# An encoder block on one core: four runs of projection pieces, four output-weight buffers, one nested expert loop

**Profiler page.** How to read it: one execution, slowest core, us unless ns; L and a number is a source line. 1 busy time by engine, 2 the same in 40 slices (tenths; PEclk the granted TensorE clock), 3 DMA queues, 4 the chain that set the end, 5 groups by cost and what they waited for, 6 DMA issues and landing times.

```text
span 1808.8 us, 23911 instructions
## 1 busy us (share of the span) xinstructions
PE 1573.7 (87%) x8440; PEld 946.8 (52%) x8441; DVE 846.9 (47%) x1981; ACT 504.7 (28%) x1011; POOL 206.9 (11%) x372
## 2 busy tenths in 40 slices
PE   6989999999999999989799578898969989696693
PEld 3554578898897666667688432333323323232231
DVE  6887877877796777856565611111101111010013
ACT  4335421122225767742312111111101111010012
POOL 1110000000001210000000022222212222221121
PEclk9999999999999999999999788999989999898896
DMA  9651023321110002025661689868892588868955
GB/s 356 222 185 60 24 86 101 94 59 47 47 47 24 25 2 82 1 82 183 199 215 70 259 334 370 343 229 297 312 359 56 172 300 319 337 220 324 405 206 192
DMA packets 122316, 327.68 MB, mean 181 GB/s; under 512 B 14814, under 2 KB 64006, under 8 KB 97570
## 3 DMA queue, kind: packets, MB, share of 16 engines
q1 hardware_dynamic: 110404, 308.36, 45.9%
q0 software_dynamic: 11744, 16.82, 4.3%
HBM read 301.74 MB, written 34.39 MB: 186 GB/s over the span
## 4 chain that ended last, share of the span: by engine, by line
PE 80%; issue 8%; DVE 7%; DMA 2%; ACT 2%; SPq 1%; POOL 0%; POOLq 0%; ACTq 0%; DVEq 0%
PE ps L1457 22%; PE ps L1192 10%; PE ps L1475 9%; PE ps L1194 9%; PE ps L1193 9%; PE ps L1315 3%; PE ps L1328 3%; PE ps L1150 3%; PE ps L1340 3%; DVE arena L1771 2%; PE ps L1186 2%; DMA arena<-in_w_mod_dram 1%; PE ps L1451 1%; PE ps L1153 1%; PE ps L1466 1%
## 5 line engine op out<-in xcount | busy, mean ns | idle before, releaser
L1457 PE MATMUL ps<-arena 128*64 128x512 f32 x1632 | 400.1, 635 | 112.9 <-issue 112.2
L1457 PEld LDWEIGHTS ps<-arena 128*64 128x64 f32 x1632 | 123.4, 145 | 346.5 <-issue 339.6
L2073 DVE TENSOR_TENSOR arena<-arena,ps 128x256 f32<-128x256 f32 x51 | 21.5, 421 | 532.1 <-ACT arena L1066 532.1
L1475 PE MATMUL ps<-arena 128*64 128x512 f32 x816 | 183.8, 592 | 0.6 <-DVE arena L2089 0.6
L1716 DVE TENSOR_SCALAR_CACHE_REDUCE arena<-arena,small 128x384 bf16<-128x384 f32 (+2 forms) x192 | 169.3, 942 | 0.0
L1070 ACT ACTIVATE arena<-ps 128x256 f32<-128x256 f32 x51 | 19.5, 383 | 441.6 <-PE ps L1466 441.6
L796 POOL DMA_INDIRECT sum_rows<-arena,ones x51 | 81.5, 1598 | 531.7 <-DVE arena L2089 508.6
L1192 PE MATMUL ps<-rounded_quad,rounded_pair 128*128 128x512 f32 x352 | 138.2, 393 | 2.5 <-ACT arena L891 2.5
L1194 PE MATMUL ps<-rounded_quad,rounded_pair 128*128 128x512 f32 x352 | 137.1, 390 | 0.0
L1193 PE MATMUL ps<-rounded_quad,rounded_pair 128*128 128x512 f32 x352 | 137.1, 390 | 0.0
L1771 DVE CUSTOM_DVE_ANT_0 arena<-ps,arena 128x896 f32<-128x896 f32 (+7 forms) x128 | 91.8, 755 | 66.6 <-PE ps L1315 66.0
(11 more groups left out here) (313 smaller groups left out, 2426.3 us busy)
## 6 DMA issues: line engine op xcount, KB each, us to landing
arena<-in_w_e_up_dram SPq DMA_DIRECT2D x64, 1024.0 KB, 11.9
arena<-in_w_e_gate_dram SPq DMA_DIRECT2D x64, 1024.0 KB, 10.2
arena<-in_w_e_down_dram SPq DMA_DIRECT2D x32, 2048.0 KB, 9.3
arena<-in_w_mod_dram SPq DMA_DIRECT2D x12, 2048.0 KB, 8.7
plain_pair<-in_w_in_dram SPq DMA_DIRECT2D x30, 512.0 KB, 5.2
arena<-in_x_dram SPq DMA_DIRECT2D x16, 512.0 KB, 7.3
gate_rows<-arena SPq DMA_DIRECT2D x16, 512.0 KB, 2.8
arena<-gate_rows SPq DMA_DIRECT2D x32, 256.0 KB, 4.3
```

Source lines behind the costliest of these rows:

```text
L1457: m = pe.matmul(ps[o * TB:(o + 1) * TB, 2, 0:2 * FQ].rearrange("p (j n) -> p j n", j=2), xT[:, k % NX, k // NX * TB:(k // NX + 1) * TB], w ...
L1475: m = pe.matmul(ps[o * TB:(o + 1) * TB, 5, 0:DQ], hidT[:, k % NH_T, k // NH_T * TB:(k // NH_T + 1) * TB], w_dn[c][:, k, o * DQ:(o + 1) * D ...
```

**Old kernel.**

- median of 3 runs: 1813.42 us
- profiled execution, own time: 1810.58 us
- profiled execution, span: 1808.8 us
- TensorE busy: 1573.7 us (87%)
- VectorE busy: 846.9 us (47%)
- ScalarE busy: 504.7 us (28%)
- mean granted TensorE clock: 0.95
- chain that ended last: PE 80%, issue 8%, DVE 7%, DMA 2%, ACT 2%

**Task.**

```python
qa, ka, va, qi, ki, wi, qb, kb, vb, fb, ga, gb = _split_cols(h @ w_in)
rel = jnp.einsum('bqhd,bsd->bqhs', qi_blk, ki) * IDX_SCALE            # 8 index heads of 64
score = jnp.einsum('bqh,bqhs->bqs', wi_blk, jax.nn.relu(rel))
_, sel = lax.top_k(jnp.where(admissible, score, NEG_INF), 256)
...
ya = oa.reshape(B, S, 512) @ w_out_a
yb = ob.reshape(B, S, 512) @ w_out_b
merged = jax.nn.sigmoid(ga) * ya + jax.nn.sigmoid(gb) * yb
y = merged @ w_out
...
def expert_block(args):                                               # tokens sorted by expert
    e, toks = args
    hid = jax.nn.silu(xt[toks] @ w_e_gate[e]) * (xt[toks] @ w_e_up[e])
    return hid @ w_e_down[e]
```

**Modification.** The 32 pieces come in four runs of eight, after the score pairs 2, 9, 14 and 19, and the relu has three buffers. Two of VectorE's sums for the modulation (`mod_sums(10)` and `(11)`) move from ahead of the scores to units 5 and 19 of them; the load of the first bias rows moves behind the scores. The output weights have a ring of four. An expert's blocks from the fourth on are done in one loop of three rounds of five. Some semaphores are merged.

```diff
-MORE = 8
+MORE = 5
-PIECE_AFTER = [0, 0, 0, 0, 1, 1, 2, 2, 5, 6, 6, 7, 8, 9, 10, 10, 11, 12, 13, 13, 14, 15, 16, 16, 17, 18, 19, 19, 20, 21, 22, 22]
+PIECE_AFTER = (2, 9, 14, 19)
...
-        relu = [at(30, U), at(31, U)]
+        relu = [at(30, U), at(31, U), at(35, U)]
...
-        w_raw = [at(u, U) for u in (13, 28)]
-        w_lo = [fr(u, U) for u in (13, 28)]
-        w_hi = [fr(u, U) for u in (34, 35)]
+        w_raw = [at(u, U) for u in (13, 9, 12, 28)]
+        w_lo = [fr(u, U) for u in (13, 9, 12, 28)]
+        w_hi = [fr(u, U) for u in (14, 36, 34, 35)]
...
-            bias_rows(0)
             for j in range(2):
                 sp.wait_ge(gate_ok, 2 * j + 2)
                 gate_store(0, j)
+            sp.wait_ge(score_ok, N_IU)
+            bias_rows(0)
...
-            for u in range(2):
-                weights_o(u)
+            weights_o(0)
             for z in range(2):
                 sp.wait_ge(gate_out[z], 16 * KT)
             sp.wait_ge(lg_done, 2 * N_U)
             for u in range(4):
+                if u >= 1:
+                    weights_o(u)
                 gates_back(u)
-            for u in range(2, N_G):
-                if u >= 4:
-                    sp.wait_ge(mg_done, 2 + u - 3)
-                    gates_back(u)
-                sp.wait_ge(yab_ps, u - 1)
+            for u in range(4, N_G):
+                sp.wait_ge(yab_ps, u - 3)
                 weights_o(u)
+                sp.wait_ge(mg_done, 2 + u - 3)
+                gates_back(u)
...
             def positive(n):
                 w = WB[B0 + n // NH]
                 act.wait_ge(rel_ps, n + 1)
-                if n >= 2:
-                    act.wait_ge(score_ok, n - 1)
+                if n == 2:
+                    act.wait_ge(k_spread, TT)
+                if n >= 3:
+                    act.wait_ge(score_ok, n - 2)
...
-                    if n == 2 * PIECE_AFTER[KT * g + KT - 1] + 1 + (g > 0):
+                    if n == 2 * PIECE_AFTER[g] + 3:
                         gate_half(g)
-                if n in (24, 26):
-                    high_slot(1, (n - 24) // 2)
+                if n in (33, 35):
+                    high_slot(1, (n - 33) // 2)
...
             for k in range(SCORE_PAIRS):
                 index_scores(2 * k)
-                for i, after in enumerate(PIECE_AFTER):
-                    if after == k:
-                        piece(i // KT, i % KT)
+                for g in range(4):
+                    if PIECE_AFTER[g] == k:
+                        for kt in range(KT):
+                            piece(g, kt)
...
                 with pe.If(3 < blocks):
-                    with pe.Fori(3, MORE) as k:
-                        with pe.If(k < blocks):
-                            token_block(first + k, c, own)
-                    with pe.If(MORE < blocks):
-                        with pe.Fori(MORE, RUN) as k:
-                            with pe.If(k < blocks):
-                                token_block(first + k, c, own)
+                    with pe.Fori(0, (RUN - 3 + MORE - 1) // MORE) as far:
+                        with pe.If(3 + MORE * far < blocks):
+                            with pe.Fori(0, MORE) as k:
+                                with pe.If(3 + MORE * far + k < blocks):
+                                    token_block(first + 3 + MORE * far + k, c, own)
...
                 low_h(t)
-                mod_sums(4 + t)
+                if t < TT - 2:
+                    mod_sums(4 + t)
...
+                for g in range(2):
+                    if n == 2 * PIECE_AFTER[g] + 1:
+                        mod_sums(10 + g)
-                if n in (26, 28):
-                    low_slot(1, (n - 26) // 2)
+                if n in (36, 38):
+                    low_slot(1, (n - 36) // 2)
```

More of the change, by code:

```diff
@@ L377, in build @@
         gfin = acc[2]
-        wo_in = [sem(f"wo_in{z}") for z in range(2)]
+        wo_in = [sem(f"wo_in{z}") for z in range(4)]
         yab_ps = sem("yab_ps")
@@ L406, in build @@
         yt_ok = sem("yt_ok")
-        sq2_ok = sem("sq2_ok")
-        ms2_ok = sem("ms2_ok")
-        sqrt2_ok = sem("sqrt2_ok")
         h2_ok = sem("h2_ok")
@@ L588, in weights_o @@
             def weights_o(u):
-                m, z = u % KT, u % 2
+                m, z = u % KT, u % 4
                 for g, w in enumerate((w_out_a, w_out_b)):
@@ L655, in _ @@
             sp.wait_ge(x1_out, 16 * TT)
-            sp.wait_ge(sq2_ok, TT)
+            sp.wait_ge(ssq_ok, 2 * TT)
             weights_dn(0, 0)
@@ L742, in _ @@
             pool.wait_ge(x1_ok, 2 * TT)
-            pool.wait_ge(sq2_ok, TT)
+            pool.wait_ge(ssq_ok, 2 * TT)
             pool.wait_ge(x1_out, 16 * TT)
@@ L887, in positive @@
                 act.wait_ge(rel_ps, n + 1)
-                if n >= 2:
-                    act.wait_ge(score_ok, n - 1)
+                if n == 2:
+                    act.wait_ge(k_spread, TT)
+                if n >= 3:
+                    act.wait_ge(score_ok, n - 2)
                 b = 2 * (n % 3)
-                act.activation(relu[n % 2][:, 0:w], ps[:, b:b + 2, :].rearrange("p a b -> p (a b)")[:, 0:w], ACT.Relu,
+                act.activation(relu[n % 3][:, 0:w], ps[:, b:b + 2, :].rearrange("p a b -> p (a b)")[:, 0:w], ACT.Relu,
                                scale=float(HD ** -0.5)).then_inc(relu_ok, 1)
@@ L951, in high_w @@
             def high_w(u):
-                act.wait_ge(wo_in[u % 2], 32 * (u // 2) + 32)
-                act.activation(w_hi[u % 2], w_raw[u % 2], ACT.Copy).then_inc(whi_ok, 1)
+                act.wait_ge(wo_in[u % 4], 32 * (u // 4) + 32)
+                act.activation(w_hi[u % 4], w_raw[u % 4], ACT.Copy).then_inc(whi_ok, 1)
             for n in range(N_IU):
@@ L1037, in _ @@
                     if t >= 1:
[L1038 to L1041, removed]
+                        act.wait_ge(ssq_ok, TT + t)
+                    act.activation(sqj, x1[t], ACT.Square, accum_out=ssq[:, t:t + 1]).then_inc(ssq_ok, 1)
+                    act.wait_ge(ms_ok, TT + t + 1)
+                    act.activation(rstd[:, t:t + 1], ssq[:, t:t + 1], ACT.Sqrt).then_inc(sqrt_ok, 1)
                 if t >= 1:
@@ L1096, in _ @@
                 if t >= 1:
[L1097 to L1100, removed]
+                    act.wait_ge(ssq_ok, 2 * TT + t)
+                act.activation(sqj, xf[t], ACT.Square, accum_out=ssq[:, t:t + 1]).then_inc(ssq_ok, 1)
+                act.wait_ge(ms_ok, 2 * TT + t + 1)
+                act.activation(rstd[:, t:t + 1], ssq[:, t:t + 1], ACT.Sqrt).then_inc(sqrt_ok, 1)
         @block.tensor
@@ L1228, in _ @@
                     pe.matmul(ps[:, 6, 0:TT * NH], ones[:], fx.rearrange("p a b -> p (a b)"), start=False, stop=True).then_inc(cum_ps, 1)
-                if k == 3:
+                if k == 5:
                     pe.wait_ge(cum_sb, 1)
@@ L1375, in _ @@
             for u in range(N_G):
-                half, z, bank = u // KT, u % 2, 2 * (u % 4)
+                half, z, bank = u // KT, u % 4, 2 * (u % 4)
                 pe.wait_ge(mg_done, max(2, u - 1))
@@ L1690, in _ @@
                 if h == 0:
-                    dve.tensor_scalar(s_blk, relu[n % 2][:, 0:w], wi[:, blk, h:h + 1], None, ALU.mult).then_inc(score_ok, 1)
+                    dve.tensor_scalar(s_blk, relu[n % 3][:, 0:w], wi[:, blk, h:h + 1], None, ALU.mult).then_inc(score_ok, 1)
                 else:
                     dve.wait_ge(score_ok, n)
-                    dve.scalar_tensor_tensor(s_blk, relu[n % 2][:, 0:w], wi[:, blk, h:h + 1], s_blk, ALU.mult, ALU.add).then_inc(score_ok, 1)
+                    dve.scalar_tensor_tensor(s_blk, relu[n % 3][:, 0:w], wi[:, blk, h:h + 1], s_blk, ALU.mult, ALU.add).then_inc(score_ok, 1)
                 if n == 1:
@@ L1697, in _ @@
                     dve.tensor_copy(cum.rearrange("p a b -> p (a b)"), ps[:, 6, 0:TT * NH]).then_inc(cum_sb, 1)
-                if n == 7:
+                if n == 11:
                     dve.wait_ge(cum_ps, 2)
@@ L1865, in low_w @@
                 dve.wait_ge(whi_ok, u + 1)
-                dve.tensor_tensor(w_lo[u % 2], w_raw[u % 2], w_hi[u % 2].bitcast(F32), ALU.subtract).then_inc(wlo_ok, 1)
+                dve.tensor_tensor(w_lo[u % 4], w_raw[u % 4], w_hi[u % 4].bitcast(F32), ALU.subtract).then_inc(wlo_ok, 1)
             for n in range(-LEAD, N_U + 2):
@@ L1938, in _ @@
                     low_m(t + 2)
-                dve.wait_ge(sq2_ok, t + 1)
-                dve.tensor_scalar(ssq[:, t:t + 1], ssq[:, t:t + 1], 1.0 / D, EPS, ALU.mult, ALU.add).then_inc(ms2_ok, 1)
-                dve.wait_ge(sqrt2_ok, t + 1)
+                dve.wait_ge(ssq_ok, TT + t + 1)
+                dve.tensor_scalar(ssq[:, t:t + 1], ssq[:, t:t + 1], 1.0 / D, EPS, ALU.mult, ALU.add).then_inc(ms_ok, 1)
+                dve.wait_ge(sqrt_ok, TT + t + 1)
                 link(dve.reciprocal(rstd[:, t:t + 1], rstd[:, t:t + 1]))
@@ L2095, in _ @@
             for t in range(TT):
-                dve.wait_ge(sq2_ok, TT + t + 1)
```

(5 more changed lines are left out.)

**After the run.** Change in run time: -7.4%.

The changed kernel takes 1679.7 us (1677.73 to 1683.56, 4 runs) against 1815.32 us in the same runs of the kernel before: ratio 0.9256, 95% interval 0.923 to 0.9281. The two profiled executions lie 127 us apart (1810.58 and 1683.56 us), so the table adds up to 127.

What follows compares the result with a forecast made beforehand. TensorE was taken to bound the kernel in the index scores with the gate projection and in the projections after attention. 1813.4 us minus 14.5 for the projections plus 5 for the scores gave 1804 us, range 1795 to 1814.

Steps and rivals of the forecast that it cites:

- The nested loop changes a few skipped rounds, under 1 us: Expert stage: the nested loop changes only a few skipped rounds for the two long experts, under 1 us.
- Four output-weight buffers: 14 to 15 us: Projections after attention: weights asked for two units earlier remove 11.5 us of TensorE waits and an estimated 3 us at half speed.
- the 11.5 us of waits: Projections after attention: TensorE's waits for late-starting second projection units, 11.5 us, should go with four buffers.
- where 3 were estimated: Projections after attention: the half-speed stretch behind the 4.6 us stall should go, an estimated 3 us.
- The scores: about plus 5: Index scores with gate projection: more waits for the relu, less fewer switches and an earlier start, net loss about 5 us.
- The relu that no piece hides any more: Index scores: about 19 pairs show the relu gap, some 14 us, of which 2 to 3 were open before: plus 12.
- fewer switches between the kinds of product: Index scores: about 20 fewer switches between the two kinds of product, 0.43 against 0.23 us, save 4 us.
- an earlier start: Index scores: the second pair starts near 137.5 instead of 144.28 us, minus four pieces (3 us), saving about 4 us.
- The third relu buffer doesn't help: Index scores: a third relu buffer brings nothing, since VectorE isn't what is waited for.
- the other side: Index scores: score runs also fall behind on VectorE and at lower clock, costing 20 us: 1819 us; slower had chance 0.10.
- the two places I had priced: The index scores with the gate projection (132 to 206 us) and the two projections after attention (795 to 903 us).

**Why the prediction was wrong.**

The main cause of the 136 us is that TensorE's code for the experts got shorter, not that it runs otherwise. The loop over experts held five copies of the token block for each of its three experts, about 1,800 instructions, and 92 instruction packets of 16 KB travelled in the expert stage: about nine for each of the ten passes. With four copies, about 1,460 instructions, 9 packets are left in the whole stage. Shown from both sides: taking only a loop that is never entered out of the kernel before gave 1684.9 us, and adding one never-taken copy for each expert to the changed kernel gave 1811.5 us. The new loop alone gave 1686.0 us, and everything but the loop 1815.0 us. The first two were run once each, but their effects are some 130 us, where all runs of one kernel lie within 19 us.

- **"The nested loop changes a few skipped rounds, under 1 us."** This is the step that failed. I priced what the engine executes and not what it must hold, and gave the expert stage no other term. The rounds alone cost as little as forecast: with the old rounds and without the unused loop the kernel took 1684.9 us, with the new loop 1686.0 us (though the routing has one long expert, not two). The row was there: 112.9 us of idle time before the gate and up products, put down to "issue", that is to nothing the profile could name. It is easily taken for waiting on weights, because the DMA engines are nine tenths busy in much of the stage. But one stall of 6.7 us at 1252.9 us begins while all DMA engines are quiet, and 92 of the 137 instruction packets fall into this stage. In place of the step's 1 us the runs showed some 130 us; by the traces of before and after, 101.3 us less idle time ahead of the gate and up products and 24.3 us less busy time of the same 1632 products.
- **How code is fetched.** The packets of the instruction queue are 16.4 KB each here (2.24 MB in 137). The Trainium skill (Runtime: NRT & Kernel Launch, section "Instruction fetch mechanics") says that code comes in blocks of 16 KiB or 256 instructions, that TensorE's instruction memory has 128 KiB, and that a taken branch to code outside of what is held must first fetch it. The trace agrees on the size of the blocks, and the packets of every pass fit the rule on the jump back. The same section puts what is held at a window of two such blocks; here the measurement decides otherwise, as a body of about 1,570 instructions (one added copy, 1678.6 us), by that size of a block an estimated 98 KiB, ran its passes with 7 such packets in the 578 us from 1062 us on, where the longer body had 69. Against the figure of 128 KiB, the body of 1,800 instructions, an estimated 113 KiB, was already fetched anew. What sets the limit below 128 KiB is open.
- **"Four output-weight buffers: 14 to 15 us."** Right in size. The output projections became 15.1 us shorter; the 11.5 us of waits went, and the products are busy for 2.4 us less (307.5 to 305.1 us), where 3 were estimated. ScalarE still waits 49.8 us for the weights, after 75.8. In the time, the kernel with the new loop, the ring and the old scores took 1668.2 us and the kernel before with the new loop alone 1686.0 us, about 18 us for the ring with its loads and the merged semaphores. The ring wasn't tried by itself.
- **"The scores: about plus 5."** The direction and the loss were right, the size was not: plus 15.3 us. The relu that no piece hides any more cost about what was forecast, 14.4 us more in waits (15.5 against 1.1) where 12 were expected. What failed are the two terms set against it, 4 us for fewer switches between the kinds of product and 4 us for an earlier start. From 126 us to the first gate product behind the scores TensorE was busy for 69.1 us where it was 66.9 before: 2.2 us more, where the switches alone should have made it 4 us less. The waits (14.4) and this (2.2), less 1.3 us of other idle time, are the 15.3. The traces show why. The second pair started at 140.98 and not near 137.5 us, because TensorE works in order and the products for the cumulated forget gates stand ahead of it; they waited 5.8 us for VectorE's short additions, as long as the first piece had waited for VectorE before. Behind that wait the first pairs and pieces again ran at the low clock (granted 0.50 from 138 to 144 us, the lower of the two levels, 1.2 GHz: 1.63 against 0.90 us for a pair, 0.43 against 0.23 us for a product). And two later pairs took 2.79 and 2.98 us where the next took 1.56 (2.7 us), at a granted clock of 0.63 from 174 to 180 us, behind stretches in which TensorE had waited for each relu. With the old scores back the kernel took 1668.2 us, 11.5 us less.
- **"The third relu buffer doesn't help."** Nothing in the traces speaks against it: the waits in the scores are TensorE's for the relu. It wasn't tried alone, nor were the merged semaphores, so neither is shown.
- **The range and the other side.** Its bounds were made of the two places I had priced. An expert stage that takes 40% of the span and has 113 us of unnamed idle time should have widened it downwards.

**What to carry to other kernels.**

When code in a loop is copied or removed, count the instructions of the loop's body, also those that never run: here a TensorE loop of about 1,570 instructions ran from what was held, and one of about 1,800 was fetched anew in every pass and cost 130 us. Idle time that the profile puts down to "issue" in a stage with branches is a reason to count the packets of the instruction queue by stage, before it is read as waiting for data. And work that fills another engine's latency is worth keeping spread out: put into four runs, the same 32 pieces left TensorE waiting for the relu in 17 places.

**What the runs showed of the hardware.**

- Fetching code anew was dear in a stage whose DMA engines were busy (shares of 0.82 and 0.66 from 1062 to 1462 us). 83 packets fewer in the expert stage (9 against 92) went with about 126 us less of waits and product time, 1.5 us for each, though the packets' own share of the engines in that stage was 0.9%. What the same packets cost beside idle DMA engines wasn't tried.
- It is a threshold. One unused copy in the loop's body (about 114 instructions) changed 1679.7 us to 1678.6 us and 54 packets to 55; three of them, one for each expert of the body, gave 1811.5 us and 137 packets.
- The faster stage also loads faster: 357 against 304 GB/s from 1062 to 1262 us, though each load of 1 MB takes longer to land, 16.6 against 11.9 us for the up weights.
